# Latent attention heads: scores as one product of 96 rows, or as 64 plain and 32 turned rows added in PSUM

## The chip, the cores and the metric

The kernel runs on one core of one Trainium2 chip. The metric is the time of one execution on the device in microseconds (us). All data are fp32. TensorE is called PE here, VectorE DVE, ScalarE ACT.

## What is computed

The program is a two-layer hybrid block (two kinds of attention, a convolution, gates), followed by a second block. The change is inside the attention of the two layers. Each layer has six latent ("mla") heads and six grouped ("gqa") heads over 1024 tokens (T) and 256 context tokens (C), together TC = 1280 keys. For the latent heads the reference does this:

```python
q = (cq @ w_uq).reshape(B, T, MLA_HEADS, MLA_NOPE + MLA_ROPE)       # 64 + 32
q = jnp.concatenate([q[..., :MLA_NOPE], axial_rope(q[..., MLA_NOPE:], row, col)], axis=-1)
k = jnp.concatenate([k_nope, k_rope], axis=-1)   # 64 rows of each head, 32 turned rows shared by all heads
s = jnp.einsum('bqgrd,bkgd->bgrqk', qi, k) * scale
p = jax.nn.softmax(s, axis=-1)
o = jnp.einsum('bgrqk,bkgv->bqgrv', p, v)
```

The first layer also computes the attention of the 256 context tokens among themselves; the second layer does not.

## The kernel before

Everything lies in one SBUF tensor, `arena`, and one PSUM tensor, `psum` (8 banks of 512 fp32 columns), addressed by column numbers. Each engine has its own instruction list, written out by hand; the order in the code is the order on the engine, and semaphores (`wait_ge`, `then_inc`) join the lists. There is no scheduler.

`attention_steps` lists the steps of a layer. One step is one tile of 128 queries for a pair of heads, s = 0 and 1. The latent steps come first: three head pairs (p) of eight tiles with 1280 keys; in the first layer each pair has two further context steps with 256 keys. The grouped steps follow. That makes 48 full latent steps, 6 latent context steps and 48 full grouped steps in the two layers.

A step u goes through these stages:

- `scores` (PE, L1249): queries times keys, into banks 0 to 2 for head 0 and 3 to 5 for head 1 (latent), or 1280 columns apart (grouped). A latent head's query and key rows 0 to 63 are plain and rows 64 to 95 turned, so one product has 96 rows. It runs in pieces of 512, 512 and 256 keys, head 0 first. Grouped heads have 64 rows each, in partitions 0 to 63 and 64 to 127, and pieces of 256 keys are issued for head 0 and head 1 in turn.
- `top` (DVE, L1356): the maximum over the keys. `exp` (ACT, L1325): the exponentials and their sum, which set `prob_ready[s]`.
- `turn` (PE, L1268): transposes of the probabilities, five groups g of four 128x128 tiles. A latent step puts them alternately into banks 6 and 7, a grouped one into banks 5, 6 and 7. `move` copies each group to SBUF, on DVE (L1372) or ACT (L1330), as `mover` says.
- `values` (PE, L1287): the product with the values, into bank 7, then the row sums (L1291). `mixed` (DVE, L1387 and L1389) scales the result and signals PE that bank 7 is free again.

A matmul of the code is two MATMULs with a weight load each in the profile; a transpose is one.

The scores of step u + 1 are written among the turns of step u. `turns_first` decides how: with 0 a piece of scores and a group of turns alternate, and ACT moves the even groups; with 2 both groups 0 and 1 are turned first, then come all the scores, then the other turns, and DVE moves groups 0 and 1. In a latent step it is 2 only right after a change of head pair and when the next step is grouped. `scores` of a head waits until `exp` has read that head's older scores.

After tile 3 of pairs 0 and 1, and ahead of the first step, `pe_heads` (L1174, L1180, L1185) projects the next pair's keys and queries; `act_heads` (L1192, L1197, L1202) and `dve_heads` (L1209, L1210, L1215) move them to SBUF and turn the 32 rows.

Of the kernel before, what the change touches and what calls it, by code (L numbers as in the profile page):

```python
# [17 lines left out]
ALU = mybir.AluOpType  # L18
# [122 lines left out]
QM_AT = [U_AT, U_AT + TC, KR_AT, GV_AT]  # L141
# [103 lines left out]
def program(nc, io):  # L245
# [740 lines left out]
    def act_heads_stage(t, l):  # L986
# [33 lines left out]
        for b in range(4):  # L1020
            nc.scalar.activation(sb(KM_AT + b * TC, TC, 64, 96), sb(KR_AT, TC, 0, 32), ACT.Copy)
# [113 lines left out]
    def score_chunks(step):  # L1135

        if step[0] == "mla":
            return [[(s, c0, n)] for s in range(2) for c0, n in chunks(step[4] * P)]
        return [[(s, c0, 256) for s in range(2)] for c0 in range(0, step[4] * P, 256)]
# [48 lines left out]
    def act_heads(t, l, p):  # L1188
        width = layer_shapes(l)
        t.eng.wait_ge(proj_done[0].sem, t.next(proj_done[0]))  # L1190
        for s in range(2):
            last = nc.scalar.activation(sb(KM_AT + (2 * (p % 2) + s) * TC, TC, 0, 64), ps(0, TC, 64 * s, 64 * s + 64), ACT.Copy)  # L1192
        last.then_inc(prep_moved[0].sem, 1)
        if width > T:
            t.eng.wait_ge(proj_done[1].sem, t.next(proj_done[1]))
            for s in range(2):
                last = nc.scalar.activation(sb(QM_AT[2 * (p % 2) + s] + T, C, 64, 96), ps(SLOT + T, C, 32 * s, 32 * s + 32), ACT.Copy,  # L1197
                                            scale=MQ ** -0.5)
            last.then_inc(prep_moved[1].sem, 1)
        t.eng.wait_ge(proj_done[0].sem, t.next(proj_done[0]))  # L1200
        for s in range(2):
            last = nc.scalar.activation(sb(QM_AT[2 * (p % 2) + s], width, 0, 64), ps(0, width, 64 * s, 64 * s + 64), ACT.Copy,  # L1202
                                        scale=MQ ** -0.5)
        last.then_inc(prep_moved[0].sem, 1)

    def dve_heads(t, l, p):
# [6 lines left out]
        for s in range(2):  # L1213
            r = (32 * s, 32 * s + 32)
            nc.vector.tensor_tensor(sb(QM_AT[2 * (p % 2) + s], T, 64, 96), sb(T1_AT, T, *r), sb(T2_AT, T, *r), ALU.add)\  # L1215
                .then_inc(q_turned[s].sem, 1)


    def pe_attention(t, l):
# [10 lines left out]
        def scores(u, chunk):  # L1230
            kind, p, tile, k0, nkt, _ = steps[u]
            for s, c0, n in chunk:
# [9 lines left out]
                if kind == "mla":  # L1242
                    q, keys = sb(QM_AT[2 * (p % 2) + s] + tile * P, P, 0, MQ), sb(KM_AT + (2 * (p % 2) + s) * TC + k0 * P + c0, n, 0, MQ)
                else:
                    r = (64 * s, 64 * s + 64)
# [6 lines left out]
                if c0 + n == nkt * P:  # L1252
                    last.then_inc(score_done[s].sem, 1)
# [43 lines left out]
        for chunk in score_chunks(steps[0]):  # L1297
            scores(0, chunk)
        for u, step in enumerate(steps):
            ahead = score_chunks(steps[u + 1]) if u + 1 < len(steps) else []  # L1300
            groups = turn_groups(step)
            first = turns_first(steps, u)
# [7 lines left out]
            if first:  # L1310
                for g in range(first, len(groups)):
                    turn(u, g, groups[g])
# [38 lines left out]
    def dve_attention(t, l):  # L1351
# [42 lines left out]
        for u, step in enumerate(steps):  # L1394
# [3 lines left out]
            if not packed(step):  # L1398
                scales()
# [5 lines left out]
            if packed(step):  # L1405
                scales()
# [2200 lines left out]
```

## Time and profile before

| | us |
|---|---|
| median of 3 runs (4578.76 to 4582.53) | 4581.44 |
| the profiled execution, its own time | 4579.41 |
| its span in the profile | 4577.3 |
| PE busy in the span | 4391.5 (96%) |
| DVE busy | 2581.9 (56%) |
| ACT busy | 1274.1 (28%) |
| chain that ended last, share of PE | 92% |
| of it the scores' line L1249 | 7% |

Busy time of PE is the union of its MATMUL records, whose ends are modelled; so a MATMUL of 592 ns may be followed 0.43 us after its start by the next. The granted clock of the whole execution is 0.986. The latent steps lie between 474 and 744 us (first layer) and 1428 and 1669 us (second layer) from the start of the span.

### The profile page before, as it was taken

To read this page: it belongs to the slowest core of one execution; us is meant where nothing else is said; L and a number is where in the kernel's file an instruction comes from. 1 tells how busy PE (TensorE), PEld (TensorE's weight loads), DVE (VectorE), ACT (ScalarE), POOL (GpSimd) and SP (SyncE) were. 2 spreads that over 40 slices of the span, in tenths; PEclk is the share of its full clock that TensorE was granted. 3 is DMA by queue.
4 is the path that set the end of the run, shared out by engine and by line. 5 is a ranking of instruction groups with operands and counts; after the bars stand their busy time and mean duration, and the time that the engine had idled before them with its cause. 6 is when DMAs were issued, how large, how long until landed. Compare 5 with 4: busy or idle time off the path is not lost.

```text
span 4577.3 us, 48797 instructions
## 1 busy us (share of the span) xinstructions
PE 4391.5 (96%) x19804; PEld 2517.8 (55%) x19804; DVE 2581.9 (56%) x4374; ACT 1274.1 (28%) x2046; POOL 56.0 (1%) x82
## 2 busy tenths in 40 slices
PE   7998999999998999999999899999999999999997
PEld 3554667886444678844467645555544444444443
DVE  6677556754576567528952314544443555566554
ACT  3004445523014455222023402333200311110033
POOL 1000000000000000000000000000000000000000
PEclk9999999999999999999999999999999999999998
DMA  7212000021120000200110020000022111111111
GB/s 281 76 60 87 1 1 1 2 106 60 46 97 14 1 1 2 82 28 28 37 37 28 19 76 16 19 19 10 28 83 69 60 46 46 46 37 65 46 51 69
DMA packets 50621, 215.65 MB, mean 47 GB/s; under 512 B 5024, under 2 KB 5024, under 8 KB 46816
## 3 DMA queue, kind: packets, MB, share of 16 engines
q1 hardware_dynamic: 36512, 142.62, 9.2%
q0 software_dynamic: 13888, 69.93, 4.0%
q8 instruction: 157, 2.57, 0.2%
q14 instruction: 64, 0.52, 0.0%
HBM read 189.46 MB, written 23.07 MB: 46 GB/s over the span
## 4 chain that ended last, share of the span: by engine, by line
PE 92%; DVE 4%; ACT 2%; issue 1%; DMA 1%; POOL 0%; DVEq 0%; ACTq 0%; PEld 0%; PEldq 0%; SPq 0%; POOLq 0%
PE psum L2741 20%; PE psum L702 9%; PE psum L1249 7%; PE psum L1287 5%; PE psum L1268 5%; PE psum L1916 5%; PE psum L1517 4%; PE psum L2366 4%; PE psum L395 3%; PE psum L2695 3%; PE psum L2029 3%; PE psum L2019 2%; PE psum L2707 2%; PE psum L2056 2%; PE psum L2388 2%; PE psum L2417 1%
## 5 line engine op out<-in xcount | busy, mean ns | idle before, releaser
L2741 PE MATMUL psum<-arena 128*128 128x512 f32 x2184 | 937.7, 592 | 0.9 <-DVEq L378 0.9
L2741 PEld LDWEIGHTS psum<-arena 128*128 128x128 f32 x2184 | 414.9, 190 | 523.0 <-issue 521.6
L3046 DVE TENSOR_TENSOR arena<-arena,psum 128x512 f32<-128x512 f32 x280 | 192.2, 686 | 406.7 <-PE psum L2741 398.2
L702 PE MATMUL psum<-arena 128*128 128x512 f32 x952 | 410.0, 592 | 0.0
L1249 PE MATMUL psum<-arena 64*128 64x256 f32 (+2 forms) x1584 | 384.6, 442 | 6.8 <-ACT arena L1202 5.7
L702 PEld LDWEIGHTS psum<-arena 128*128 128x128 f32 x952 | 180.9, 190 | 223.8 <-issue 222.2
L1268 PEld LDWEIGHTS psum<-arena 128*128 128x128 f32 x1968 | 226.8, 141 | 134.0 <-issue 110.4
L1325 ACT ACTIVATE arena<-psum,arena 128x1280 f32<-128x1280 f32 (+1 forms) x216 | 265.8, 1240 | 110.8 <-DVE arena L1356 105.7
L1268 PE MATMUL psum<-arena 128*128 128x128 f32 x1968 | 278.2, 276 | 10.9 <-DVE arena L1389 5.5
L1330 ACT ACTIVATE arena<-psum 128x512 f32<-128x512 f32 x294 | 164.7, 598 | 295.0 <-PE psum L1268 295.0
L1287 PE MATMUL psum<-arena 128*64 128x128 f32 x3936 | 238.7, 275 | 5.6 <-DVE arena L1372 3.8
L1287 PEld LDWEIGHTS psum<-arena 128*64 128x64 f32 x3936 | 212.9, 137 | 32.6 <-issue 16.6
L1517 PE MATMUL psum<-arena 128*128 128x256 f32 (+1 forms) x1120 | 221.2, 359 | 6.9 <-ACT arena L1655 4.2
L1916 PE MATMUL psum<-arena 128*128 128x512 f32 x512 | 226.1, 597 | 0.0
L1249 PEld LDWEIGHTS psum<-arena 64*128 64x128 f32 (+1 forms) x1584 | 185.8, 189 | 51.3 <-issue 32.5
L1517 PEld LDWEIGHTS psum<-arena 128*128 128x128 f32 x1120 | 195.5, 190 | 33.5 <-ACT arena L1655 5.4
L1356 DVE TENSOR_REDUCE arena<-psum 128x1 f32<-128x1280 f32 (+1 forms) x120 | 152.0, 1272 | 66.5 <-PE psum L1249 66.5
L2695 PE MATMUL psum<-arena 128*128 128x512 f32 x384 | 173.0, 611 | 10.8 <-ACT arena L2854 10.8
L2366 PE MATMUL psum<-arena 128*128 128x512 f32 x392 | 181.7, 606 | 0.0
L864 DVE SCALAR_TENSOR_TENSOR arena<-arena 128x1024 f32<-128x1024 f32 (+1 forms) x180 | 172.6, 1014 | 2.1
L798 DVE TENSOR_TENSOR arena<-arena,psum 128x512 f32<-128x512 f32 x119 | 81.7, 687 | 156.9 <-PE psum L702 144.8
L1983 DVE TENSOR_SCALAR_CACHE_REDUCE arena<-arena 128x384 f32<-128x384 f32 (+2 forms) x192 | 169.0, 943 | 1.1
(313 smaller groups left out, 5512.1 us busy)
## 6 DMA issues: line engine op xcount, KB each, us to landing
arena<-stream SPq DMA_DIRECT2D x228, 512.0 KB, 3.6
arena<-mod_t POOLq DMA_DIRECT2D x32, 512.0 KB, 4.8
arena<-mod_w POOLq DMA_DIRECT2D x4, 2048.0 KB, 26.3
gated<-arena POOLq DMA_DIRECT2D x8, 1024.0 KB, 4.8
arena<-stream SPq DMA_DIRECT2D x6, 1024.0 KB, 9.9
arena<-x SPq DMA_DIRECT2D x4, 1280.0 KB, 16.5
gated<-arena POOLq DMA_DIRECT2D x4, 1280.0 KB, 4.7
arena<-gated SPq DMA_DIRECT2D x1, 5120.0 KB, 15.3
```

Source lines behind the costliest of these rows:

```text
L702: last = nc.tensor.matmul(ps(PROJECT_BANKS[p], 512), lhsT=lhsT(k), rhs=rhs(k), start=k == 0, stop=k == 3)
L864: last = nc.vector.scalar_tensor_tensor(sb(acc, n), sb(u + i, n), par("dw", off=2 * i + j), sb(acc, n), ALU.mult, ALU.add)
L1249: last = nc.tensor.matmul(ps(score_at(steps[u], s) + c0, n), lhsT=q, rhs=keys, start=True, stop=True)
L1268: last = nc.tensor.transpose(ps(bank(steps[u], g) + i * P, P), sb(P_AT + s * TC + j * P, P), con("ident", P))
L1287: nc.tensor.matmul(ps(BANK7, P, 64 * s, 64 * s + 64), lhsT=sb(at + 64 * s, 64), rhs=sb(PT_AT + (s * nkt + j) * P, P), start=j == 0, stop=j ...
L1325: nc.scalar.activation(sb(P_AT + s * TC, n), ps(score_at(steps[u], s), n), ACT.Exp, bias=sb(MX_AT + s), accum_out=sb(SUM_AT + s)).then_inc ...
L1517: ins = nc.tensor.matmul(ps(out_bank(q, p), h), lhsT=lhsT(k), rhs=rhs(k), start=first and k == 0, stop=k == 3, skip_group_check=not first)
L1916: last = nc.tensor.matmul(ps((b % 2) * 1024 + c0, w), lhsT=sb(W_AT + (g % 2) * 1024 + k * P, P), rhs=x_rhs(k, c0, w), start=k == 0, stop=k ...
L2366: last = nc.tensor.matmul(ps(BANK6, HALF), lhsT=lhsT(k), rhs=rhs(k), start=k == 0, stop=k == 3)
L2695: last = nc.tensor.matmul(ps(ring(q), HALF), lhsT=sb(tail_w(n) + k * P, P), rhs=rhs(k), start=k == 0, stop=k == KD - 1)
L2741: last = nc.tensor.matmul(ps(pair_bank(j, p), HALF), lhsT=lhsT(k), rhs=rhs(k), start=k == 0, stop=k == nk - 1)
L3046: step(nc.vector.tensor_tensor(out, a, b, op), ev)
```

## The change

The latent scores are made in two parts. Queries and keys are laid out anew: `NOPE_AT` and `NOPE_KEYS_AT` hold the 64 plain rows of head 0 in partitions 0 to 63 and those of head 1 in 64 to 127; `ROPE_AT` and `ROPE_KEYS_AT` hold 32 turned rows four times, in partitions 0, 32, 64 and 96 (of the queries each head's rows twice). The part "nope" has 64 rows and issues head 0 and head 1 in turn; the part "rope" has 32 rows and issues four products of 512 keys, each in a row group and a bank of its own, then two of 256 keys, with `start=False`, so that they are added to what "nope" left. As the row groups of "nope" and "rope" differ, a "rope" piece waits on `half_scored` for the "nope" products of its banks.

The order changes with it: `turns_first` is 2 everywhere; group 2 is turned between "nope" and "rope", groups 3 and 4 after "rope". `act_heads` moves both heads in one ACTIVATE; `dve_heads` writes each head's turned rows twice.

```diff
-QM_AT = [U_AT, U_AT + TC, KR_AT, GV_AT]
+NOPE_KEYS_AT, ROPE_KEYS_AT = [KM_AT, KM_AT + TC], KM_AT + 2 * TC
+NOPE_AT, ROPE_AT = [U_AT, KR_AT], [U_AT + TC, GV_AT]
...
         if step[0] == "mla":
-            return [[(s, c0, n)] for s in range(2) for c0, n in chunks(step[4] * P)]
+            return [[("nope", s, c0, w) for s in range(2)] for c0, w in chunks(n)]
+    def rope_chunks(step):
...
+        runs = chunks(step[4] * P)
+        if len(runs) == 1:
+            return [[("rope", s, *runs[0]) for s in range(2)]]
+        return [[("rope", s, *run) for run in runs[:2] for s in range(2)], [("rope", s, *runs[2]) for s in range(2)]]
...
     def turns_first(steps, u):
-        grouped_next = u + 1 < len(steps) and steps[u + 1][0] == "gqa"
-        return 2 if grouped_next or packed(steps[u]) or (u and steps[u - 1][5]) else 0
+        return 2
...
-        for s in range(2):
-            last = nc.scalar.activation(sb(KM_AT + (2 * (p % 2) + s) * TC, TC, 0, 64), ps(0, TC, 64 * s, 64 * s + 64), ACT.Copy)
+        nc.scalar.activation(sb(NOPE_KEYS_AT[p % 2], TC), ps(0, TC), ACT.Copy).then_inc(prep_moved[0].sem, 1)
...
-            nc.vector.tensor_tensor(sb(QM_AT[2 * (p % 2) + s], T, 64, 96), sb(T1_AT, T, *r), sb(T2_AT, T, *r), ALU.add)\
-                .then_inc(q_turned[s].sem, 1)
+            for at in (64 * s, 64 * s + 32):
+                last = nc.vector.tensor_tensor(sb(ROPE_AT[p % 2], T, at, at + 32), sb(T1_AT, T, *r), sb(T2_AT, T, *r), ALU.add)
+            last.then_inc(q_turned[s].sem, 1)
...
+            if chunk[0][0] == "rope":
+                t.eng.wait_ge(half_scored.sem, t.next(half_scored, 4 if len(chunk) == 4 else 2))
...
+                if part == "nope":
+                    q, keys = sb(NOPE_AT[p % 2] + tile * P, P, *r), sb(NOPE_KEYS_AT[p % 2] + k0 * P + c0, n, *r)
+                elif part == "rope":
+                    r = (64 * s + 32, 64 * s + 64) if c0 == 512 else (64 * s, 64 * s + 32)
+                    q, keys = sb(ROPE_AT[p % 2] + tile * P, P, *r), sb(ROPE_KEYS_AT + k0 * P + c0, n, *r)
...
-                last = nc.tensor.matmul(ps(score_at(steps[u], s) + c0, n), lhsT=q, rhs=keys, start=True, stop=True)
+                last = nc.tensor.matmul(ps(score_at(steps[u], s) + c0, n), lhsT=q, rhs=keys, start=part != "rope", stop=True,
+                                        skip_group_check=part == "rope")
+                if part == "nope":
+                    last.then_inc(half_scored.sem, 1)
...
-            for g in range(min(first, len(groups))):
+            for g in range(min(2, len(groups))):
                 turn(u, g, groups[g])
-            for i in range(max(len(ahead), len(groups))):
-                if i < len(ahead):
-                    scores(u + 1, ahead[i])
-                if not first and i < len(groups):
-                    turn(u, i, groups[i])
+            ropes = rope_chunks(steps[u + 1]) if u + 1 < len(steps) else []
+            for chunk in score_chunks(steps[u + 1]) if u + 1 < len(steps) else []:
+                scores(u + 1, chunk)
+            if ropes and len(groups) > 2:
+                turn(u, 2, groups[2])
+            for chunk in ropes:
+                scores(u + 1, chunk)
+            for g in range(3 if ropes else 2, len(groups)):
+                turn(u, g, groups[g])
             values(u, len(groups))
```

On PE, an ordinary full latent step stood like this before, from the row sums of one step to the values of the next (L1249 scores, L1268 turns, L1287 values, L1291 row sums; the shapes are partitions x columns of what is written):

```order
L1291 MATMUL psum<-arena 64x128 x2
L1249 MATMUL psum<-arena 128x512
L1268 MATMUL psum<-arena 128x128 x4
L1249 MATMUL psum<-arena 128x512
L1268 MATMUL psum<-arena 128x128 x4
L1249 MATMUL psum<-arena 128x256
L1268 MATMUL psum<-arena 128x128 x4
...
L1249 MATMUL psum<-arena 128x256
L1287 MATMUL psum<-arena 64x128 x20
```

In the changed kernel the same place, on PE, reads as follows (L1261 scores of both parts, L1283 turns, L1302 values; the waits are those of the first instruction of a row):

```order
L1283 MATMUL psum<-arena 128x128 [waits turn_moved_1]
L1261 MATMUL psum<-arena 128x512 [waits prob_ready_1]
L1261 MATMUL psum<-arena 128x512 x2
L1261 MATMUL psum<-arena 128x256 x2
L1283 MATMUL psum<-arena 128x128 [waits turn_moved_1]
L1283 MATMUL psum<-arena 128x128 x3
L1261 MATMUL psum<-arena 128x512 [waits half_scored]
L1261 MATMUL psum<-arena 128x512 x3
L1261 MATMUL psum<-arena 128x256 [waits half_scored]
L1261 MATMUL psum<-arena 128x256
L1283 MATMUL psum<-arena 128x128 [waits turn_moved_1]
L1283 MATMUL psum<-arena 128x128 x3
```

All the scores now stand between the turns of groups 1 and 3, in two blocks with one group of turns between them; groups 0 and 1 follow directly on the row sums, and groups 3 and 4 directly precede the values.

On DVE, at a change of head pair, `dve_heads` and the first part of the step after it stood like this before:

```order
L1210 SCALAR_TENSOR_TENSOR arena<-psum,arena 64x1024
L1215 TENSOR_TENSOR arena<-arena 32x1024 x2
L1387 TENSOR_TENSOR arena<-arena,psum 128x128
L1389 TENSOR_TENSOR arena<-arena,psum 128x128
L1377 RECIPROCAL arena<-arena 128x2
L1380 TENSOR_SCALAR arena<-arena 128x128 x2
L1372 COPY arena<-psum 128x512 x2
```

In the changed kernel DVE has this there (L1221 the turned rows, L1401 and L1403 `mixed`, L1386 the copies):

```order
L1215 SCALAR_TENSOR_TENSOR arena<-psum,arena 64x1024
L1221 TENSOR_TENSOR arena<-arena 32x1024 x4
L1401 TENSOR_TENSOR arena<-arena,psum 128x128
L1403 TENSOR_TENSOR arena<-arena,psum 128x128
L1386 COPY arena<-psum 128x512 x2
L1391 RECIPROCAL arena<-arena 128x2
L1394 TENSOR_SCALAR arena<-arena 128x128 x2
```

Four additions of 32x1024 stand ahead of `mixed` where there were two, and the copies stand ahead of the reciprocal.

## Rows read from the trace of the kernel before

**Rows 1.** Busy time by window: stretch, its length, each engine's busy us (instructions).

```profile
496.50:505.76 9.26, 9.26 (x79) 6.54 (x80) 5.40 (x9) 4.57 (x8) 0.00 (x0) 1.00 0.00 1
...
762.24:769.64 7.40, 7.40 (x87) 6.38 (x88) 5.50 (x12) 4.19 (x8) 0.00 (x0) 1.00 0.01 2
```

**Rows 2.** The chain that ended last: start, us, engine, line.

```profile
1482.43 4.30 PE psum L1249 x12
```

**Rows 3.** PE by window (line L1249 alone), inside one grouped step.

```profile
758.40:758.67 0.27, 0.27 (x2) 1.00 0.00 0
758.67:758.70 0.03, 0.03 (x4) 1.00 0.00 0
```

**Rows 4.** Timeline of a grouped step: start, us, engine, line, [idle before <-releaser].

```profile
760.72 1.53 PE L1268 MATMUL psum<-arena 128*128 128x128 f32 x12
...
762.17 2.40 PE L1287 MATMUL psum<-arena 128*64 128x128 f32 x40
...
764.73 1.09 PE L1268 MATMUL psum<-arena 128*128 128x128 f32 x8
...
765.75 0.49 PE L1249 MATMUL psum<-arena 64*128 64x256 f32 x2
```

**Rows 5.** Timeline, last latent step of layer 2, whose next step is grouped.

```profile
1666.52 2.40 PE L1287 MATMUL psum<-arena 128*64 128x128 f32 x40
...
1669.07 1.44 PE L1268 MATMUL psum<-arena 128*128 128x128 f32 x8
...
1669.51 0.29 DVE L1389 TENSOR_TENSOR arena<-arena,psum 128x128 f32<-128x128 f32 x1
...
1670.44 2.43 PE L1249 MATMUL psum<-arena 64*128 64x256 f32 x20
...
1672.80 1.09 PE L1268 MATMUL psum<-arena 128*128 128x128 f32 x8
...
1673.49 1.08 ACT L1330 ACTIVATE arena<-psum 128x512 f32<-128x512 f32 x2 [3.92 <-PE psum L1268]
...
1674.73 1.53 PE L1287 MATMUL psum<-arena 128*64 128x128 f32 x24
```

**Rows 6.** Timeline of an ordinary latent step, DVE and ACT.

```profile
496.54 1.49 DVE L1356 TENSOR_REDUCE arena<-psum 128x1 f32<-128x1280 f32 x1 [1.04 <-PE psum L1249]
498.06 1.33 ACT L1325 ACTIVATE arena<-psum,arena 128x1280 f32<-128x1280 f32 x1 [1.36 <-DVE arena L1356]
```

**Rows 7.** Busy time by window: last full step of a pair, then its context steps.

```profile
562.63:580.57 17.94, 17.51 (x126) 11.56 (x128) 10.15 (x23) 8.65 (x18) 0.00 (x0) 1.00 0.00 1
...
555.92:562.63 6.71, 6.06 (x69) 5.16 (x68) 4.39 (x10) 3.67 (x8) 0.00 (x0) 1.00 0.00 0
```

**Rows 8.** Timeline, change of head pair, layer 2.

```profile
1478.62 2.46 DVE L1215 TENSOR_TENSOR arena<-arena 32x1024 f32<-32x1024 f32 x2
...
1481.78 0.66 PE L1268 MATMUL psum<-arena 128*128 128x128 f32 x4 [1.82 <-DVE arena L1389]
...
1482.27 4.46 PE L1249 MATMUL psum<-arena 96*128 96x512 f32 x12
```

**Rows 9.** Timeline, change of head pair, layer 1.

```profile
526.73 2.46 DVE L1215 TENSOR_TENSOR arena<-arena 32x1024 f32<-32x1024 f32 x2
...
531.07 4.56 PE L1249 MATMUL psum<-arena 96*128 96x512 f32 x12 [0.52 <-ACT arena L1202]
```

**Rows 10.** Timeline, first latent step of layer 2.

```profile
1424.84 2.46 DVE L1215 TENSOR_TENSOR arena<-arena 32x1024 f32<-32x1024 f32 x2
...
1427.78 4.56 PE L1249 MATMUL psum<-arena 96*128 96x512 f32 x12 [2.14 <-ACT arena L1202]
...
1439.93 2.29 PE L1287 MATMUL psum<-arena 128*64 128x128 f32 x38
```

**Rows 11.** Timeline, first latent step of layer 1.

```profile
469.55 2.46 DVE L1215 TENSOR_TENSOR arena<-arena 32x1024 f32<-32x1024 f32 x2
...
473.78 7.34 PE L1249 MATMUL psum<-arena 96*128 96x512 f32 x14 [2.57 <-ACT arena L1202]
```

More of the change, by code:

```diff
@@ L1135, in score_chunks @@
     def score_chunks(step):
+        n = step[4] * P
         if step[0] == "mla":
-            return [[(s, c0, n)] for s in range(2) for c0, n in chunks(step[4] * P)]
-        return [[(s, c0, 256) for s in range(2)] for c0 in range(0, step[4] * P, 256)]
+            return [[("nope", s, c0, w) for s in range(2)] for c0, w in chunks(n)]
+        return [[("whole", s, c0, 256) for s in range(2)] for c0 in range(0, n, 256)]
+    def rope_chunks(step):
+        if step[0] != "mla":
+            return []
+        runs = chunks(step[4] * P)
+        if len(runs) == 1:
+            return [[("rope", s, *runs[0]) for s in range(2)]]
+        return [[("rope", s, *run) for run in runs[:2] for s in range(2)], [("rope", s, *runs[2]) for s in range(2)]]
     def score_at(step, s):
@@ L1196, in act_heads @@
             for s in range(2):
-                last = nc.scalar.activation(sb(QM_AT[2 * (p % 2) + s] + T, C, 64, 96), ps(SLOT + T, C, 32 * s, 32 * s + 32), ACT.Copy,
-                                            scale=MQ ** -0.5)
+                for r in (64 * s, 64 * s + 32):
+                    last = nc.scalar.activation(sb(ROPE_AT[p % 2] + T, C, r, r + 32), ps(SLOT + T, C, 32 * s, 32 * s + 32), ACT.Copy, scale=MQ ** -0.5)
             last.then_inc(prep_moved[1].sem, 1)
         t.eng.wait_ge(proj_done[0].sem, t.next(proj_done[0]))
[L1201 to L1204, printed above, removed]
+        nc.scalar.activation(sb(NOPE_AT[p % 2], width), ps(0, width), ACT.Copy, scale=MQ ** -0.5).then_inc(prep_moved[0].sem, 1)
     def dve_heads(t, l, p):
@@ L1231, in scores @@
             kind, p, tile, k0, nkt, _ = steps[u]
-            for s, c0, n in chunk:
+            end = nkt * P
+            if chunk[0][0] == "rope":
+                t.eng.wait_ge(half_scored.sem, t.next(half_scored, 4 if len(chunk) == 4 else 2))
+            for part, s, c0, n in chunk:
                 if u:
@@ L1296, in pe_attention @@
         waiting[:] = [True, True]
-        for chunk in score_chunks(steps[0]):
+        for chunk in score_chunks(steps[0]) + rope_chunks(steps[0]):
             scores(0, chunk)
         for u, step in enumerate(steps):
-            ahead = score_chunks(steps[u + 1]) if u + 1 < len(steps) else []
             groups = turn_groups(step)
-            first = turns_first(steps, u)
-            for g in range(min(first, len(groups))):
+            for g in range(min(2, len(groups))):
                 turn(u, g, groups[g])
-            for i in range(max(len(ahead), len(groups))):
-                if i < len(ahead):
-                    scores(u + 1, ahead[i])
-                if not first and i < len(groups):
-                    turn(u, i, groups[i])
-            if first:
-                for g in range(first, len(groups)):
-                    turn(u, g, groups[g])
+            ropes = rope_chunks(steps[u + 1]) if u + 1 < len(steps) else []
[7 more added lines that the diff above has]
+                turn(u, g, groups[g])
             values(u, len(groups))
@@ L1404, in dve_attention @@
                     move(u, g, groups[g])
-            if packed(step):
-                scales()
+            scales()
             if u + 1 < len(steps) and packed(steps[u + 1]):
```

11 lines of the change are left out of this document (3 added, 8 removed).

## The prediction

> **What bounds the kernel now.** The first view is busy time by window, laid over one ordinary latent step. In 9.26 us PE is busy 9.26 us; DVE has 5.40 and ACT 4.57 [rows 1]. So the latent steps are bound by PE, and work of DVE and ACT costs only where PE waits for it. The grouped step beside it takes 7.40 us, PE again busy throughout [rows 1]. The chain of work gives the share of the scores: the twelve MATMULs of one latent step take 4.30 us on end [rows 2]. Two heads of 1280 keys in two passes are 5120 columns, 0.84 ns each. The rest of the step, 20 transposes, values and row sums, is 9.26 - 4.30 = 4.96 us and stays.
>
> A look into a grouped step shows what products in different row groups do: between 758.40 and 758.67 two are in flight and none starts, and in the 0.03 us after it two more start [rows 3]. In the code both passes of head 0 stand ahead of those of head 1, so PE lets a product pass one that waits for its own row group. The whole run of 20 takes 2.36 us to the next turns (1670.44 to 1672.80 [rows 5]), where 2560 columns at 0.84 ns are 2.15. The pairing is perfect; 0.21 us goes for entering and leaving the row-tiled state.
>
> **The change: the products.** "Nope" is 2560 paired columns, like the grouped run: 2.36 us. "Rope" is four products of 512 keys at once and two of 256 at once, in two passes: 1536 columns, 1.29 us, and 0.21 for entering and leaving, 1.50. The trace has no product of 32 rows. Bounds for the rope part: 1.29 us, if the switch is free, and, if only two products run at a time, 2560 columns and the switch, 2.36. I take 1.50, since the pairs of [rows 3] are perfect. So the products cost 2.36 + 1.50 = 3.86 for 4.30.
>
> The loss is in what stands around them. All blocks below are start to start, so that a change of state is in them. Eight turns ahead of row-tiled scores take 1.02 us (764.73 to 765.75), twelve ahead of the values 1.45 (760.72 to 762.17) [rows 4]; so four cost 0.43, and a block of four 1.02 - 0.43 = 0.59. Before, turns and 96-row scores followed each other without such a price. The Trainium skill (TensorEngine Tiling (Array Packing), Key Properties) says that a change of tiling mode drains TensorE; it gives no figure, and the start-to-start times agree with it.
>
> **The change: two new waits.** The last latent step of layer 2 already has the new order of groups 0 and 1, and it is the best row for it [rows 5]. First, groups 0 and 1 follow directly on the row sums. Group 1 goes into bank 7, which `mixed` has not read yet: its second product starts at 1669.51 and lasts 0.29. So the block from the first turn to the scores takes 1670.44 - 1669.07 = 1.37 us, not 1.02. Before, a piece of scores covered that. Queued behind the waiting turn are all of the next scores. Second, the values write bank 7, which group 3 used; its copy, now on ACT, must be done. In [rows 5] the first copy begins 0.69 us after the turns (1672.80 to 1673.49) and two take 1.08; one by itself 0.60, half of that and the tail. So a group turned first and copied at once is free at 0.69 + 0.60 = 1.29, and with 0.05 to reach PE the values start 1.34 after group 3's first turn, where eight turns unhindered take 1.02. Before, the last piece of scores covered this copy.
>
> One full step is then: values and row sums to the first turn 2.55 (1666.52 to 1669.07 [rows 5]), groups 0 and 1 with the wait 1.37, nope 2.36, group 2 0.59, rope 1.50, groups 3 and 4 with the wait 1.34. Sum 9.71 us for 9.26: **+0.45 us**. There are 36 such steps (16 in layer 1, 20 in layer 2; the last full step ahead of the grouped ones has this order already): +16.2.
>
> What is late next? Both heads' scores now end together. Their maxima take 1.49 us each and the exponentials about 1.33 each with a read of 0.2 [rows 6]. From group 3's first turn that is 0.10 + 2 x 1.49 + 1.45 = 4.5 us to head 1's probabilities, and the next nope part starts 1.34 + 2.55 + 1.37 = 5.26 after it. 0.7 us is to spare, so this chain costs nothing in a full step; if the two waits above were not there (0.67 together) it would just begin to decide. DVE has 5.4 us of work in 9.7 and its copy of group 0 waits behind `mixed`, but is needed only 3.7 us later.
>
> **The change: the other places.** The three full steps ahead of context steps score 256 keys: 2.55 + 1.37 + 0.64 + 0.59 + 0.64 + 1.34 = 7.13 for 6.71 [rows 7], together +1.3.
>
> At the four changes of head pair DVE writes the turned rows four times instead of twice, 1.23 us each (2.46 for two [rows 8]). `mixed` is queued behind them, and group 1's turn waits for it: 1481.78 before [rows 8], 2.46 later now; the scores move from 1482.27 to 1484.73. From their start to the values I count 2.36 + 0.59 + 1.50 + 1.34 = 5.79 after. Before, all scores stood on end there too: 4.30 [rows 2], then twelve turns with their wait for ACT's copies, 1.93 (1672.80 to 1674.73 [rows 5]), 6.23 in all. So 2.46 - 0.44 = +2.0 in layer 2. In layer 1 DVE now ends at 526.73 + 4.92 = 531.65; with `mixed` (0.61), 0.06 and the four turns (0.59) the scores start at 532.9, not 531.07 [rows 9]: +1.8 - 0.4. Four places: 2 x 2.0 + 2 x 1.4 = +6.8. ACT's single ACTIVATE saves 1.0 to 1.2 us at each, but DVE is later, so it brings nothing.
>
> At the first step of layer 2 the scores wait for DVE until 1424.84 + 4.92 = 1429.8 instead of 1427.78 [rows 10]. From there the chain is bare: scores 3.86, 4.5 to head 1's probabilities, then 5.79 to the values, 14.2 us, for 1427.78 to 1439.93 = 12.15, since head 0's maximum no longer starts under head 1's scores. +4.1. In layer 1 DVE ends at 469.55 + 4.92 = 474.5 for 473.78 [rows 11]: +0.7 + 2.1. Together +6.9.
>
> The context steps are latency too (17.94 us from the last full step to the first of the next pair [rows 7]). The same +2.1 falls on the next pair's first step, and its scores start after the context turns instead of before them: 0.6 (four turns) to 2.0, I take 1.0 to 1.4. Twice +3; and +2 over the rest. **+8**, bounds +3 and +12.
>
> Sum: 16.2 + 1.3 + 6.8 + 6.9 + 8 = **+39.2 us**. The sum is made against the profiled execution, 4579.4, which lies 2 us under the median of the three runs and within their spread. 4579.4 + 39.2 = 4619.
>
> **Rivals.** (1) *Quads don't form fully.* Two at a time cost 2.36 for 1.50, +0.86 in each of 48 full scorings: 4660. For it: the trace shows only two at once, and four need PE to look past three waiting second passes; against it: those pairs form without a loss.
>
> (1b) *Passes in program order.* If head 1's first pass could not start before head 0's second, nope would take five slots of 0.43 us and two of 0.215 (2.58 for 2.15), and the four products of rope five slots for two: +0.43 + 1.29 = +1.7 a step, 4619 + 82 = 4700. Against it: two products start together in [rows 3], and a grouped run in that order would be eleven slots of 0.215, 2.37 + 0.21, not 2.36. The Trainium skill (TensorE: Matmul & The Clock Gate, The mechanism) holds just this rule, that MATMULs start and end in strict program order; here the measurement decides against it.
>
> (2) *The waits are shorter.* If group 1 and the values find bank 7 free, 36 x 0.67 = 24 us go, and some of it at the other places: 4595. Against it: group 1's wait stands in [rows 5].
>
> (3) *Faster.* PE reaches over the waits as it does over a busy row group, or changes state at no cost: of 9.71, 0.67 for waits and about 0.7 for the two excursions (0.42 in the products, the rest in the turns) go. The step is then 8.3 to 8.7, with head 1's probabilities as the limit; 36 x -0.8 = -29 and some +20 at the other places: 4570. It decides if the ordinary step takes less than 9.26 - 23/36 = 8.6. Against it: the 0.35 in front of the scores in [rows 5] are such a wait that PE did not pass.
>
> (4) *Nothing changes*, as the gains and losses cancel: needs a step of about 8.6 to 8.8.
>
> **Chances.** Forecast as worked out, 4605 to 4635: 0.53. Rival 1: 0.18. Rival 1b: 0.02. Rival 2, 4592 to 4605: 0.13. Rival 4 and near it: 0.06. Rival 3: 0.08. The range reaches from rival 2 to rival 1: 4592 to 4664. A measurement of this kernel tells about 0.2% (9 us) from no change. Slower by over 0.2% holds everything above 4590: 0.87; same 0.06; faster 0.07.
>
> **What the profile would show.** In a full latent step, start to start: 9.7 us; nope 2.36 and rope 1.50; a DVE-released wait of 0.3 ahead of a turn once a step, and an ACT-released wait of 0.3 ahead of the values. The maxima run under turns and values with no PE wait on `prob_ready`. DVE's turned rows take 4.9 us at each change of pair and the first scores come after them. The prediction is wrong if rope takes 2.3 (rival 1), if the two waits are missing (rival 2), or if head 1's probabilities are what nope waits for.

## The result and the profile after

The changed kernel takes 4633.25 us (median of 4 runs, 4632.21 to 4637.49), where the kernel before takes 4581.98 (4 runs on the same chip): ratio 1.0118, interval 1.0106 to 1.013. It is slower by about 51 us, or 1.2%. The forecast was 4619, with a range of 4592 to 4664.

The profiled execution took 4637.49 us (span 4635.5). It is the slowest of its four, so it lies 58 us over the profiled one of before, where the medians differ by 51. "Nope" and "rope" are the 64-row and the 32-row part of the scores, as in the code. An ordinary step of the changed kernel, in the chain that ended last (start, us, what):

```profile
493.08 2.40 PE psum L1302 x40
495.48 0.24 PE psum L1306 x4
495.72 0.02 issue
495.75 0.30 DVE arena L1401
496.05 0.02 issue
496.07 0.30 DVE arena L1403
496.37 0.04 issue
496.41 0.66 PE psum L1283 x4
497.07 2.35 PE psum L1261 x12
499.42 0.58 PE psum L1283 x4
500.00 1.49 PE psum L1261 x12
501.49 0.60 PE psum L1283 x4
502.09 0.02 issue
502.11 0.61 ACT arena L1344
502.72 0.04 issue
502.76 0.32 PE psum L1302
```

From 493.08 to 502.76 are 9.68 us, where [rows 1] had 9.26. Nope is 2.35 (497.07 to 499.42) and rope 1.49 (500.00 to 501.49). Two stretches are new in the chain: `mixed` on DVE ahead of group 1's turns, and ACT's copy ahead of the values. The same step by window (length, then busy us of PE, PEld, DVE, ACT, POOL, and the granted clock), and three places where TensorE had been idle:

```profile
493.08:502.77 9.69, 9.31 (x89) 6.27 (x90) 5.37 (x10) 4.35 (x8) 0.00 (x0) 1.00 0.01 2
541.55:543.55 2.00, 2.00 (x6) 0.69 (x4) 0.00 (x0) 0.00 (x0) 0.00 (x0) 0.50 0.00 0
588.00:590.00 2.00, 2.00 (x9) 1.20 (x9) 1.48 (x5) 0.94 (x2) 0.00 (x0) 0.53 0.00 0
1465.00:1475.00 10.00, 6.97 (x24) 3.04 (x23) 2.89 (x2) 2.21 (x3) 0.00 (x0) 0.50 0.00 0
```

PE is idle 0.38 us of the step; before it was never idle there. In the other three windows the granted clock is 0.50 to 0.53, the level of 1.2 GHz. The timeline shows what stood ahead of the first of them (a change of head pair, compare [rows 9]; idle stretches and what ended them stand in brackets):

```profile
533.93 4.92 DVE L1221 TENSOR_TENSOR arena<-arena 32x1024 f32<-32x1024 f32 x4
...
538.88 0.29 DVE L1401 TENSOR_TENSOR arena<-arena,psum 128x128 f32<-128x128 f32 x1
...
539.55 0.66 PE L1283 MATMUL psum<-arena 128*128 128x128 f32 x4 [3.41 <-DVE arena L1403]
...
540.14 4.12 PE L1261 MATMUL psum<-arena 64*128 64x512 f32 x12
...
544.18 0.65 PE L1283 MATMUL psum<-arena 128*128 128x128 f32 x4
```

TensorE stood 3.41 us for DVE's four turned rows and `mixed`, and then the nope products took 4.12 us, where the timeline of an ordinary step gives them 2.42. All four changes of pair look so (4.12, 3.76, 4.21 and 4.01 us, behind idle stretches of 3.41, 3.41, 4.27 and 4.27). The first step of layer 2 is the costliest place, compare [rows 10]:

```profile
1463.74 7.49 PE L1261 MATMUL psum<-arena 64*128 64x512 f32 x22 [0.91 <-DVE arena L1221]
...
1471.26 2.89 DVE L1370 TENSOR_REDUCE arena<-psum 128x1 f32<-128x1280 f32 x2 [7.57 <-PE psum L1261]
...
1474.26 1.97 PE L1283 MATMUL psum<-arena 128*128 128x128 f32 x8 [3.03 <-ACT arena L1339]
```

By the starts of the values in both traces, the loss of the profiled pair, 58 us, is divided so (us):

| place | forecast | measured |
|---|---|---|
| 36 ordinary steps | +16.2 | +15.7 (0.435 each) |
| 3 full steps ahead of context steps | +1.3 | +1.0 |
| 4 changes of pair | +6.8 | +12.6 |
| 2 first steps | +6.9 | +14.9 |
| context steps and what follows them | +8 | +11.4 |
| grouped steps | 0 | +1.7 |
| outside the attention | 0 | about +1 |

Places that an edit does not touch differ by some us from one profiled execution to the next. The first step of layer 2, from the keys' projection to its first values, takes 33.01 us here and 29.02 in the run with idle products at the changes of pair, which leaves that step as it is.

### The profile page after: what moved, and what is told of

Read it like the earlier page. It is cut to its first block, busy times and chain, and to the rows that moved or that the text cites. A ratio compares the mean times of both kernels' runs of the same rounds, so it can differ in the third digit from the quotient of the medians.

```text
span 4635.5 us, 50003 instructions
## 1 busy us (share of the span) xinstructions
PE 4420.7 (95%) x20404; PEld 2515.1 (54%) x20404; DVE 2600.1 (56%) x4392; ACT 1252.3 (27%) x2034; POOL 56.1 (1%) x82
## 4 chain that ended last, share of the span: by engine, by line
PE 90%; DVE 5%; ACT 3%; issue 1%; DMA 1%; POOL 0%; DVEq 0%; ACTq 0%; PEld 0%; PEldq 0%; POOLq 0%
PE psum L2752 20%; PE psum L703 9%; PE psum L1261 7%; PE psum L1302 5%; PE psum L1283 5%; PE psum L1927 5%; PE psum L1528 4%; PE psum L2377 4%; PE psum L396 3%; PE psum L2706 3%; PE psum L2040 2%; PE psum L2030 2%; PE psum L2067 2%; PE psum L2718 2%; PE psum L2399 2%; PE psum L925 1%
## 5 line engine op out<-in xcount | busy, mean ns | idle before, releaser
L2752 PEld LDWEIGHTS psum<-arena 128*128 128x128 f32 x2184 | 414.9, 190 | 523.0 <-issue 521.6
L1261 PE MATMUL psum<-arena 64*128 64x256 f32 (+3 forms) x2184 | 341.5, 490 | 5.2 <-DVE arena L1221 3.6
L1283 PE MATMUL psum<-arena 128*128 128x128 f32 x1968 | 286.0, 284 | 37.3 <-ACT arena L1339 16.5
L703 PEld LDWEIGHTS psum<-arena 128*128 128x128 f32 x952 | 180.9, 190 | 223.8 <-issue 222.4
L1283 PEld LDWEIGHTS psum<-arena 128*128 128x128 f32 x1968 | 213.4, 143 | 118.0 <-issue 63.4
L1261 PEld LDWEIGHTS psum<-arena 64*128 64x128 f32 (+1 forms) x2184 | 187.9, 193 | 124.1 <-issue 104.9
L1302 PE MATMUL psum<-arena 128*64 128x128 f32 x3936 | 238.7, 275 | 13.8 <-ACT arena L1344 11.8
L1302 PEld LDWEIGHTS psum<-arena 128*64 128x64 f32 x3936 | 212.8, 137 | 37.2 <-ACT arena L1344 30.9
L1528 PEld LDWEIGHTS psum<-arena 128*128 128x128 f32 x1120 | 197.5, 192 | 33.7 <-ACT arena L1666 5.4
```

The costliest lines, as they stand in the source:

```text
L703: last = nc.tensor.matmul(ps(PROJECT_BANKS[p], 512), lhsT=lhsT(k), rhs=rhs(k), start=k == 0, stop=k == 3)
L1283: last = nc.tensor.transpose(ps(bank(steps[u], g) + i * P, P), sb(P_AT + s * TC + j * P, P), con("ident", P))
L1302: nc.tensor.matmul(ps(BANK7, P, 64 * s, 64 * s + 64), lhsT=sb(at + 64 * s, 64), rhs=sb(PT_AT + (s * nkt + j) * P, P), start=j == 0, stop=j ...
L1528: ins = nc.tensor.matmul(ps(out_bank(q, p), h), lhsT=lhsT(k), rhs=rhs(k), start=first and k == 0, stop=k == 3, skip_group_check=not first)
L2752: last = nc.tensor.matmul(ps(pair_bank(j, p), HALF), lhsT=lhsT(k), rhs=rhs(k), start=k == 0, stop=k == nk - 1)
```

## The experiments

Each kernel is compared with runs of the kernel before on the same chip. There are three such groups: `rope_pairs`, `old_products`, `mid_turns` and `mixed_first` against 4580.38 us; `split_turns`, `warm` and `eased` against 4580.91; the last two against 4579.37.

### Four products at once, or two

Run `rope_pairs`: all rope products in one row group of each head, so that only two can run together:

```diff
-                    r = (64 * s + 32, 64 * s + 64) if c0 == 512 else (64 * s, 64 * s + 32)
+                    r = (64 * s, 64 * s + 32)
```

> The changed kernel with all turned-row products in the first 32 rows of each head's half, so that only two row groups are in use. If the four products of 512 keys really run at once (theory), this makes two at a time: the turned block goes from 1.49 to 2.35 us, the ordinary step from 9.69 to 10.55, and 48 scorings cost +41 us: ratio to before 1.020 to 1.021. Rival: the four never ran at once, the block is short for another reason; then nothing changes, step 9.69, ratio 1.012.

4671.08 us, ratio 1.0201 (1.0184 to 1.0218). Timeline, one step:

```profile
500.66 2.42 PE L1261 MATMUL psum<-arena 64*128 64x512 f32 x12
...
503.60 2.42 PE L1261 MATMUL psum<-arena 32*128 32x512 f32 x12
...
505.95 1.09 PE L1283 MATMUL psum<-arena 128*128 128x128 f32 x8
```

Rope takes 2.35 us (503.60 to 505.95), as long as nope, and the step 10.55. The trace of the changed kernel shows the four directly (PE by window, line L1261 alone: four MATMULs start within 0.03 us, and the same four are in flight for the next 0.50):

```profile
499.93:499.96 0.03, 0.03 (x4) 1.00 0.00 0
499.96:500.46 0.50, 0.50 (x4) 1.00 0.00 0
```

So in the changed kernel four products do run at once, and rival 1 is out. Four at once save 0.86 us a step.

### The old products in the new order

Run `old_products`: the kernel before with its 96-row products, but in the order of the changed kernel: groups 0 and 1 turned first, group 2 in the middle of the scores, and the reciprocal behind the copies (the last edit is not shown):

```diff
-        grouped_next = u + 1 < len(steps) and steps[u + 1][0] == "gqa"
-        return 2 if grouped_next or packed(steps[u]) or (u and steps[u - 1][5]) else 0
+        return 2
...
+            for chunk in ahead[:half]:
+                scores(u + 1, chunk)
+            if latent_next:
+                turn(u, 2, groups[2])
+            for chunk in ahead[half:]:
+                scores(u + 1, chunk)
```

> The kernel before with its 96-row products and its two turned-row additions, but in the order of the changed kernel (groups 0 and 1 of the turns first, group 2 among the scores, groups 3 and 4 behind them, the reciprocal behind the copies). My theory, that the new order brings two waits for bank 7 which the cheaper products do not pay for: ordinary step 2.55 + 1.27 + 4.30 + 0.44 + 1.29 = 9.85 us (before 9.25, after 9.69), in all some +31 us, ratio 1.007. Rival, that the order costs nothing and the split products with their changes of state cost all: step 9.25, ratio 1.000 to 1.002.

4604.82 us, ratio 1.0052 (1.0035 to 1.0069):

```profile
502.27 2.31 PE L1248 MATMUL psum<-arena 96*128 96x512 f32 x6
...
504.43 0.60 PE L1267 MATMUL psum<-arena 128*128 128x128 f32 x4
...
504.86 2.31 PE L1248 MATMUL psum<-arena 96*128 96x512 f32 x6
...
507.01 1.04 PE L1267 MATMUL psum<-arena 128*128 128x128 f32 x8
...
508.30 2.40 PE L1286 MATMUL psum<-arena 128*64 128x128 f32 x40 [0.25 <-ACT arena L1331]
```

Here a group of turns costs 0.43 us start to start (504.43 to 504.86), in the changed kernel 0.58. The step is 9.86 us, +0.60 over before. So the order alone loses more than the whole step of the change does (0.44), and the new products give back 0.17. The order's price in 36 steps is some 22 us of the kernel's +24. This is less than the +31 expected, though the step came out as expected (9.85). Of the rest, the context steps and what stands beside them add 2.2 us, the grouped context steps 1.5 (3.20 us for 2.86, from the place of the reciprocal) and the first step of layer 2 2.0. But old products in this order lose nothing at the changes of pair (19.71, 19.71, 18.06 and 18.06 us from the keys' projection to the next values, for 19.85, 21.54, 18.20 and 18.20 before), where the changed kernel loses 12.6.

### Group 1 out of the wait

Run `mid_turns`: only group 0 is turned ahead of nope; groups 1 and 2 stand between nope and rope:

```diff
+            split = 1 if ropes and len(groups) > 2 else 2
+            for g in range(min(split, len(groups))):
+                turn(u, g, groups[g])
...
             if ropes and len(groups) > 2:
+                turn(u, 1, groups[1])
                 turn(u, 2, groups[2])
```

> The changed kernel with group 1 turned behind the plain products, together with group 2, so that DVE's scaling is done when bank 7 is wanted. Theory: the first of the two waits (0.35 us) goes and the second stays: step 2.55 + 0.59 + 2.36 + 1.02 + 1.50 + 1.34 = 9.36 us, or 9.45 if the plain products of head 1 now wait for its probabilities; -9 to -12 us on the changed kernel, ratio to before about 1.0095. Rival: the wait only moves, to prob_ready or to another copy, and the step stays at 9.6 to 9.7, ratio 1.011 to 1.012.

4612.72 us, ratio 1.0072 (1.0055 to 1.0089), a step of 9.35:

```profile
495.56 0.65 PE L1283 MATMUL psum<-arena 128*128 128x128 f32 x4
...
496.14 2.43 PE L1261 MATMUL psum<-arena 64*128 64x512 f32 x12
```

The wait for `mixed` (0.34 a step) is gone and nothing comes in its place. It explains 12 of the 16 us lost in ordinary steps. The whole kernel gained 20 us, more than the 9 to 12 expected. In its profile the four changes of pair together are 5.4 us shorter than in the changed kernel and the entry into the grouped steps 2.6; at three of the changes, and at the entry, the products behind the wait ran at full pace.

### One more excursion

Run `split_turns`: from that kernel, group 1 alone is put among the nope products, behind the second of three pairs:

```diff
             for i, chunk in enumerate(score_chunks(steps[u + 1]) if u + 1 < len(steps) else []):
                 scores(u + 1, chunk)
+                if split == 1 and i == min(1, len(score_chunks(steps[u + 1])) - 1):
+                    turn(u, 1, groups[1])
             if ropes and len(groups) > 2:
-                turn(u, 1, groups[1])
```

> The kernel with the two middle groups of transposes between the parts (mid_turns), with one of the two moved: group 1 is turned after the second of three pairs of nope products, so TensorE goes from 64-row products to 128-row transposes and back once more in each latent step. Nothing else changes. Theory (each excursion between products on part of the rows and on all of them costs some 0.35 us, half of the 0.70 that an ordinary step of the changed kernel pays beyond its products and waits): an ordinary step goes from 9.35 to 9.70 us, the kernel from 4612.7 to about 4625. Rival (a change of form costs nothing and the excess was waiting for copies): 9.35 us and about 4613, or less, because group 1 is copied sooner.

4635.72 us, ratio 1.0118 (1.0101 to 1.0135):

```profile
497.90 2.00 PE L1261 MATMUL psum<-arena 64*128 64x512 f32 x8
...
499.83 0.66 PE L1283 MATMUL psum<-arena 128*128 128x128 f32 x4
...
500.42 0.70 PE L1261 MATMUL psum<-arena 64*128 64x256 f32 x4
...
501.05 0.65 PE L1283 MATMUL psum<-arena 128*128 128x128 f32 x4
...
501.63 1.56 PE L1261 MATMUL psum<-arena 32*128 32x512 f32 x12
```

The step is 9.70 us, as the price of 0.35 for an excursion said. The nope products in two blocks take 1.93 + 0.63 = 2.56 us start to start, for 2.36 in one (496.14 to 498.50 in the kernel that it started from), and two blocks of four turns 0.59 + 0.58 for 1.02 in one of eight: +0.20 and +0.15. PE waits for nothing between them. The median is 11 us over the forecast: 36 times 0.35 gives 12.6 of the 23 us over the kernel that it started from. The profiled executions differ by 17.3 us, and there 12.6 are in the steps and 4.7 at the changes of pair (89.66 us in all, for 84.95), where the clock fell at the second and the fourth here and at the third there. The profiled one is the fastest of its four, so where its median lost another 5.5 us isn't settled. The verdict rests on the ordinary steps, which all read 9.70 but one of 10.46 right behind such a fall.

### DVE finishes the step first

Run `mixed_first`: at a change of pair DVE does `mixed` before the turned rows:

```diff
-            if u:
+            if u and not steps[u - 1][5]:
                 mixed(u - 1)
...
             if step[5]:
+                mixed(u)
                 dve_heads(t, l, step[5])
```

> The changed kernel with DVE's scaling of the finished step placed ahead of the turned rows at the four changes of head pair. Theory: what PE waits for there is DVE's queue. Group 1's wait of 3.4 to 4.3 us goes; the scores then wait for the turned rows themselves and start 1.25 us earlier. With the same half clock behind the idle stretch that is 4 x 1.25 = -5 us (ratio 1.0107); if the shorter idle stretch keeps the clock at full, another 1.7 us at each, -12 us (ratio 1.009). Rival: the scaling in the queue is not what decides; no change, 1.012. Ordinary steps stay 9.69 in every case.

4620.0 us, ratio 1.0091 (1.0074 to 1.0108). From the keys' projection to the next values the four changes take 19.98, 23.26, 19.11 and 19.12 us; in the changed kernel they take 22.91, 22.86, 22.60 and 21.99, and before 19.85, 21.54, 18.20 and 18.20. Three are shorter by 2.9 to 3.5 us each: the nope products are let go earlier, as expected, and they ran at full clock. At the first of them 1.25 us is the shorter wait and 1.7 the clock. The second had the same waits, but the clock fell there (0.53 between 636 and 641 us), and it is no shorter:

```profile
633.77 1.12 PE L1261 MATMUL psum<-arena 64*128 64x512 f32 x2 [0.45 <-ACT arena L1209]
...
635.64 4.04 PE L1261 MATMUL psum<-arena 64*128 64x512 f32 x10 [0.76 <-DVE arena L1221]
```

At the first change these ten took 2.41 us behind the same 0.76 us of idle time.

### Keeping TensorE busy while it waits

Run `warm`: the changed kernel with 17 idle products at each change of pair, into a bank that is free (their results are not used). They start when head 0's turned rows are ready:

```diff
+                if g == 1 and u and steps[u - 1][5]:
+                    t.eng.wait_ge(q_turned[0].sem, t.next(q_turned[0]))
+                    early[0] = True
+                    for i in range(17):
+                        nc.tensor.matmul(ps(SLOT, P), lhsT=con("ident", P), rhs=con("ident", P), start=True, stop=True)
                 turn(u, g, groups[g])
```

> The changed kernel, with 17 idle products of 128 columns into a bank of PSUM that is free there, put on TensorE at the four changes of pair, between the first group of transposes and the second, where TensorE had stood for 3.41 to 4.27 us until VectorE was through with four turned rows. They compute nothing that is used. Theory (the idle stretch lets TensorE's clock fall to half, and the falls are a part of the loss that the sum left out): at the three changes of pair whose nope products took 4.12, 3.76 and 4.21 us, they take 2.4 us, as in every ordinary step, K projection to next values goes from 22.91, 22.86 and 22.60 us to between 20.7 and 21.4, the two other stretches of the kernel (contexts, first steps) stay, and the whole is 5 to 7 us shorter, near 4627. Rival (the clock falls for another reason than TensorE's idle time there): the nope products keep their 3.8 to 4.2 us and the time stays. Rival (the products only add work): the changes of pair get up to 0.4 us longer each.

4627.0 us (4623.11 to 4630.12), ratio 1.0094 (1.0077 to 1.0111). The changed kernel, measured apart, has 1.0118 (1.0106 to 1.013), so the totals alone barely separate the two. The timeline of the place shown above:

```profile
535.71 4.06 PE L1324 MATMUL psum<-arena 128*128 128x128 f32 x34 [0.29 <-DVE arena L1221]
...
539.61 0.60 PE L1286 MATMUL psum<-arena 128*128 128x128 f32 x4
...
540.14 2.42 PE L1264 MATMUL psum<-arena 64*128 64x512 f32 x12
...
542.49 0.65 PE L1286 MATMUL psum<-arena 128*128 128x128 f32 x4
```

The nope products are at 2.42 us again, at all four places. So at these places the idle stretch is what lets the clock fall, and the fall costs about 1.6 us. The changes of pair come to 21.93, 21.93, 21.07 and 21.07 us, 4.4 less in all than in the changed kernel; layer 1 gained less than expected, because one idle product takes 0.23 us and 17 of them end later than DVE does.

### All easings in one kernel

Run `eased`: groups 1 and 2 between the parts, `mixed` first, scales before the moves in steps of one group, and a later wait for the turned rows (the first two are edited as above and not shown again):

```diff
+                    if s:
+                        t.eng.wait_ge(q_turned[0].sem, t.next(q_turned[0]))
+                        late[0] = True
+                if part == "rope" and s and late[0]:
+                    t.eng.wait_ge(q_turned[1].sem, t.next(q_turned[1]))
...
+            if len(groups) == 1:
+                scales()
```

> All the easings that the runs so far point to, in one kernel with the products of the change: groups 1 and 2 of transposes between the nope and the rope products; VectorE finishes the step at a change of pair before it takes the next pair's turned rows; the nope products wait for the first head's turned rows alone (whose ready mark also says that VectorE has read the bank) and only the second rope block for the second's; scales before moves in the steps of one group again. Theory (what is left of the loss lies in first steps and after the context, where four products at once finish both heads' scores together, so that maxima, exponentials and transposes stand one behind the other): ordinary step 9.35 us (3.6 us over before in 36), K projection to values at a change of pair 18.5 to 19.2 us in layer 1 and 16.9 to 17.6 in layer 2 (1 us or more under before), the steps of one group 2.86 us again, the step after the context still 3.5 to 4.5 us over before, first steps 3 to 5 us over: in all 4590 to 4600, slower than before by 0.2 to 0.4%. Rival (the clock alone makes the loss outside the steps): within 5 us of before. Rival (waiting later for the turned rows only moves the wait): changes of pair as in mid_turns (20.4 us), 4605 to 4610.

4588.42 us (4586.51 to 4592.77, 10 runs), ratio 1.0017 (1.0007 to 1.0026), a little under the 4590 to 4600 expected. Steps 9.35; changes of pair 18.54, 18.54, 17.49 and 17.49, each shorter than before; the grouped context steps 2.86 again. What is left of the loss: +3.6 in the steps, +2.0 and +4.3 in the first steps, +4.0 and +3.0 behind the context steps, +2.1 at the entry into the grouped steps.

### The rest with the clock kept up, and the kernel before with the same two helps

Runs `eased_kept_on` and `before_kept_on`: the eased kernel with idle products at the first steps and behind the context steps; and the kernel before with `mixed` first and such products at its first steps:

```diff
+        def keep_on(n):
+            for i in range(n):
+                nc.tensor.matmul(ps(BANK6, P), lhsT=con("ident", P), rhs=con("ident", P), start=True, stop=True)
...
+            if not u or len(turn_groups(steps[u - 1])) == 1 and len(groups) > 1:
+                keep_on(9 if u else 12)
```

> The eased kernel (4588.42 us) with idle products again, into the bank of the first group of transposes, which is free there: 4 ahead of the first scores of a layer, 12 behind them, 9 behind the last step of one group, where TensorE stands for 1.1 to 3.0 us. In the runs of warm one such product took 0.23 to 0.24 us. Theory (what the eased kernel still loses outside its steps is half from the clock, which falls after these idle stretches, half from the latency of scores that end together): the 64-row products behind them take 2.4 us in place of 4.82, 4.99, 3.73 and 3.22, the grouped scores ahead of the first grouped step about 2.6 in place of 4.35, so 9 to 11 us in all, which gives 4577 to 4580, equal to before within what can be told. Rival (the clock's falls only move to the next idle stretch): 4585 to 4589.

4585.6 us (4576.53 to 4588.67, 11 runs), ratio 1.0008 (0.9999 to 1.0017). This total missed the 4577 to 4580 expected and lies where the rival had it (4585 to 4589); the places decide. The same two stretches, the nope products at layer 1's first step and the first grouped step's scores, by window, without the idle products and then with them:

```profile
479.15:483.90 4.75, 4.75 (x13) 3.51 (x13) 0.69 (x1) 0.30 (x2) 0.00 (x0) 0.52 0.00 0
...
756.52:760.81 4.29, 4.29 (x22) 3.64 (x21) 1.52 (x5) 0.25 (x2) 0.00 (x0) 0.60 0.00 0
```

```profile
480.06:483.21 3.15, 3.15 (x13) 1.49 (x12) 0.69 (x1) 0.76 (x2) 0.00 (x0) 1.00 0.00 0
754.86:757.51 2.65, 2.65 (x22) 2.29 (x21) 1.51 (x5) 0.24 (x2) 0.00 (x0) 1.00 0.03 6
```

4.75 us at a clock of 0.52 become 3.15 at 1.00. So the falls did not move elsewhere, as the rival had it. The nope products don't reach 2.4: they start 0.66 us after head 1's exponentials do, which take 1.33 and whose end head 1's products wait for. In the attention 7.0 us went (9 to 11 were expected). The median moved 2.8; in this profile the long stretch between the two layers' attentions, which the edit doesn't touch, was 4.3 us longer.

> The kernel before, with the two things that helped the changed one and need nothing of it: VectorE finishes the step at a change of pair before it takes the next pair's turned rows, and idle products (10 and 8 ahead of the first scores of a layer, 3 behind them) into a free bank of PSUM keep TensorE on. If the clock theory holds, the first scores of layer 1, of which 14 matmuls took 7.34 us in the trace of before, take some 5.3 (about 2 us less), the change of pair that took 21.54 us where its like took 19.85 comes to 19.9, and the two changes of pair of layer 2 lose 0.5 us each: 3 to 5 us in all, 4576 to 4578, ratio 0.999. Rival (the fall at the second change of pair has nothing to do with the 0.95 us of idle time that this takes away, and idle products only add work): 4579 to 4583.

4576.69 us (4573.18 to 4580.59, 11 runs), ratio 0.9994 (0.9985 to 1.0003): the total is as expected (4576 to 4578) but can't be told from before. The change of pair that took 21.54 us takes 19.85, those of layer 2 17.70 each, and the first step of layer 1, from the keys' projection to its first values, 1.25 less (about 2 were expected).

## Why the prediction was right, and where it was not

- **Four at once, in full.** Right: rope 1.49 for 1.50 forecast; the run with pairs gave 2.35. Rival 1b wanted 2.58 for each part and is out with it.
- **Entering and leaving the row-tiled state.** Right in size: nope 2.35, a group of four turns 0.58. One excursion more cost 0.35. The rule of the Trainium skill (TensorEngine Tiling (Array Packing), Key Properties), that a change of mode drains TensorE, agrees with such a cost; it gives no figure, and what makes up the 0.35 us no run here tells.
- **The two waits.** Right: the DVE wait ahead of group 1 and ACT's ahead of the values stand in the chain, the blocks are 1.37 and 1.34 us. Rival 2 is out. The run without the first is 0.34 a step faster.
- **Ordinary step +0.45.** Measured 0.435, block by block. Against old products in the same order (9.86) the new ones give back 0.47 us in the scores (2.16 + 2.15 for 2.35 + 1.49), and the three blocks of turns take 0.30 of it (groups 0 and 1 0.10, group 2 0.15, groups 3 and 4 with their wait 0.05); 0.17 is left.
- **Full steps ahead of context steps.** 7.13 was forecast and 7.11 measured. The loss over before came out smaller (0.33 for 0.42) because the forecast read 6.71 for a step of before from a window of [rows 7] that opens 0.07 us behind the start of the values; the step is 6.78.
- **What is late next.** Right in ordinary steps: no idle time for `prob_ready`.
- **Four turned rows and the queue behind them.** The mechanism was right, `mixed` and with it group 1 wait for DVE. The size was not: the step "2.46 - 0.44 = +2.0" took all work behind the wait at full clock. This is the step that failed. The nope products there took 3.8 to 4.2 us for 2.4. Four times 1.6, less the 1.7 that before lost in the same way at its own second change of pair, is 4.7 of the 5.8 us that were missing.
- **First steps and context.** "From there the chain is bare" left out the clock again: 22 MATMULs took 7.49 us (the whole scores, 24, take 3.9 at full clock). The runs with and without idle products give 2.1 and 2.3 us of clock at the two first steps, 1.0 behind one context step and 1.6 at the entry into the grouped steps. What stays (+1.9 at the first step of layer 2, +3.0 behind each context step) is the latency that the forecast named. In the changed kernel itself the falls cost more, since the clock fell earlier there. An estimate from its blocks: at the two first steps 22 nope MATMULs took 5.60 and 7.49 us, where the eased kernel has 3.38 for 22; eight turns 1.9 for 1.0; and the next nope products 4.12 and 3.74, where 3.15 is their time with the clock up. That is 4.1 and 5.6 us, less the 1.25 that before lost at its own first step, 8.4 in all. Behind the two context steps it is 0.8 each (11.5 us for 10.69) and at the entry into the grouped steps 2.6 (11.30 for 8.68).
- **Grouped context steps.** The forecast said nothing of them. Here the reciprocal behind the copies is on the path, 0.33 us each; with it ahead again they are at 2.86.

So the total came out 14 us over the forecast (the profiled pair 19) mainly by one term, the clock, which the sum didn't have. By the estimates above it is 4.7 + 8.4 + 4.2 = 17.3 us of the profiled pair's 19; the runs that take the falls away show some 12 of them. Without the falls the first steps and the context would have lost less than forecast (6.5 us for 6.9, and 7.2 for 8).

The term could have been there: in [rows 11] 14 MATMULs take 7.34 us behind 2.57 us of idle time, beside 4.56 for 12 in [rows 10]. The windows of before around it and around its second change of pair show why, and so does the row of the latter:

```profile
475.00:480.00 5.00, 5.00 (x11) 2.24 (x9) 1.49 (x1) 1.45 (x3) 0.00 (x0) 0.66 0.00 0
625.00:630.00 5.00, 5.00 (x10) 2.38 (x9) 1.49 (x1) 0.00 (x0) 0.00 (x0) 0.66 0.00 0
```

```profile
624.39 6.26 PE L1249 MATMUL psum<-arena 96*128 96x512 f32 x12 [0.52 <-ACT arena L1202]
```

Open is what decides a fall behind a short idle stretch. In before the clock fell at the second change of pair of layer 1 (21.54 us) and not at the first (19.85), where TensorE stood as long (0.95 and 0.52 us). It did not fall at the first step of layer 2 behind 2.14 us [rows 10]. At the entry into the grouped steps TensorE stands 2.66 us in the kernel before, in the changed kernel and in `mid_turns`, and the clock fell in the changed kernel alone. In `before_kept_on`, where TensorE stood 1.70 us at that second change, it didn't fall either. In `mixed_first` it fell at one of two places with equal waits, in `mid_turns` at one of two others. Behind the 3.41 and 4.27 us of the changed kernel it fell at all four. So at the short waits a single profiled execution is partly luck, and that before lost 1.7 us at one change and not at all of them is not explained.

## What to carry to other kernels

When an edit makes TensorE stand still where it didn't, price the work behind the wait at the half clock too, and look in the trace of before for a place where that has already happened. Products in parts of the array gained what was forecast (0.86 us a step from four at once), but each return to whole-array work between them cost 0.35 us; count how often such work stands between them. Before judging such a change, try its order alone with the old products: here the order lost 0.60 us a step and the products gave back 0.17.

## What the runs showed of the hardware

Four fp32 products of 32 rows and 512 columns, each in a row group and a bank of its own, run side by side: four MATMULs start within 0.03 us, and the rope part, which is four such products and two of 256 columns, takes 1.49 us, where with two at a time it takes 2.35. An excursion from whole-array transposes into row-tiled products and back costs 0.35 us (`split_turns` against `mid_turns`: 0.20 in the products, 0.15 in the transposes). A product of 128 rows and 128 columns whose result is not used takes 0.23 us (17 in 3.90 us, `warm`). Such products, put into waits of 3.4 and 4.3 us, kept the granted clock behind them at 1.00, where without them it fell to 0.50, the level of 1.2 GHz, and the nope products took 3.8 to 4.2 us for 2.4. Behind idle stretches of 0.8 to 1.3 us that follow on another of 0.45 to 1.25 the clock fell in some places and not in others with equal waits (`mixed_first`, `mid_turns`).
